# Later squares and scaling for the second prefix pass, and three first weight loads held behind x tiles

## The diff under test

For pass 1 alone (planned in prefix pass 0), the squares begin a beat later and stand 0.85 beats apart instead of 0.75, and the scalings begin 1.5 beats later and stand 0.5 beats apart instead of 0.55. With them move the sums of the squares (1.2 beats behind each square) and the RMS factor, from beat 12.75 to beat 15.25. On GpSimd's queue, the loads of weight blocks 5, 6 and 7 no longer follow the first five at once: they stand behind the constants (memsets and masks) and wait for x tiles 1, 4 and 7 of pass 1 to have landed. Blocks from 8 on stay behind them in the queue.

```diff
@@ def plan_prefix
-    plan_norm(pl, p + 1, b + 0.2, 0.75, b + 14.0, 0.55)
+    if p:
+        plan_norm(pl, p + 1, b + 0.2, 0.75, b + 14.0, 0.55)
+    else:
+        plan_norm(pl, p + 1, b + 1.2, 0.85, b + 15.5, 0.5)
@@ def gpsimd
-            for i in range(NSLOT):
+            for i in range(5):
                 if i < 2:
                     e.wait_ge(*at("xl15" if i else "xl6", 0))
                 load(i)
@@ behind the memsets and the masks
             e.memset(H[:], 0.0).then_inc(*on("const", "H"))
             e.memset(xdt[:], 0.0).then_inc(*on("const", "xdt"))
+            for i in range(5, NSLOT):
+                e.wait_ge(*at("xl%d" % (3 * i - 14), 1))
+                load(i)
             e.wait_ge(*at("wg0"))
```

## The program it belongs to

```python
h = rms_norm(x, norm_w[l])
proj = h @ w_in[l]                               # (b, s, IN_PROJ_DIM)
...
xbc = jax.nn.silu(causal_depthwise_conv(xbc, conv_w, conv_b))
...
y = ssd_chunked_scan(xs, dt, a, bm, cm) + d_skip[:, None] * xs
```

## Baseline

| | before |
|---|---|
| time, median (lowest to highest) | 3137.32 us (3137.24 to 3139.23) |
| span of the profiled execution, its slowest core | 3157.9 us |
| spans of its 8 cores | 3116.1 to 3157.9 us |
| PE busy (share of the span) | 3012.0 us (95%) |
| PEld | 1432.6 us (45%) |
| DVE | 1639.9 us (52%) |
| ACT | 1406.1 us (45%) |
| POOL | 441.3 us (14%) |

### One profiled run, no edit

The page is one execution under the profiler, slowest core; times in us unless marked ns, Lnnn a source line. Parts: engine busy times, 40 slices in busy tenths (PEclk is TensorE's granted clock), DMA queues, the critical chain, the costliest instruction groups (busy, mean ns, idle before and its releaser), DMA issues.

```text
span 3157.9 us, 49486 instructions; the slowest of 8 cores (3116.1 to 3157.9 us)
## 1 busy us (share of the span) xinstructions
PE 3012.0 (95%) x15646; PEld 1432.6 (45%) x15950; DVE 1639.9 (52%) x2590; ACT 1406.1 (45%) x2819; POOL 441.3 (14%) x828
## 2 busy tenths in 40 slices
PE   6999999999999989999999989999999899999997
PEld 2444444444444444444444434444444344444443
DVE  3887885666521346766221556764214556662114
ACT  5577655667411136566220356664111455761011
POOL 2111111111111111111111111111111111111111
PEclk9999999999999999999999999999999888999998
DMA  9988976989999989898999978989999877989996
GB/s 198 194 148 158 176 127 128 168 152 158 161 184 182 179 173 173 163 173 153 175 184 169 190 160 165 179 161 155 188 179 182 169 145 140 168 166 148 159 172 150
DMA packets 157836, 524.96 MB, mean 166 GB/s; under 512 B 17680, under 2 KB 17936, under 8 KB 153488
## 3 DMA queue, kind: packets, MB, share of 16 engines
q0 software_dynamic: 115344, 419.61, 79.2%
q1 hardware_dynamic: 42240, 102.17, 11.1%
HBM read 924.24 MB, written 17.04 MB: 298 GB/s over the span
## 4 chain that ended last, share of the span: by engine, by line
PE 61%; DVE 14%; ACT 9%; issue 8%; DMA 7%; SPq 1%; DVEq 1%; ACTq 0%; POOL 0%; POOLq 0%
PE ps L646 55%; DVE sb_cacc L1155 5%; PE ps L664 3%; DMA sb_ring<-wn 2%; DMA out<-sb_yac 2%; DMA sb_ybuf<-x_all 2%; ACT sb_dec L979 2%; ACT sb_e L969 1%; DVE sb_scT L1234 1%; ACT sb_cacc L878 1%; ACT L969 1%; ACT sb_dec L985 1%; DMA sb_dec<-acd 1%; SPq L506 1%; DVE sb_hT L1043 1%
## 5 line engine op out<-in xcount | busy, mean ns | idle before, releaser
L646 PE MATMUL ps<-sb_hT,sb_ring 128*128 128x512 bf16 x7745 | 1770.9, 383 | 26.5 <-ACT sb_gz L890 8.8
L646 PEld LDWEIGHTS ps<-sb_hT,sb_ring 128*128 128x128 bf16 x7936 | 773.3, 98 | 935.9 <-issue 87.8
L558 POOL DMA_DIRECT2D sb_ring<-wn x800 | 425.0, 533 | 2671.3 <-PE ps L646 2276.8
L1155 DVE SCALAR_TENSOR_TENSOR sb_cacc<-sb_xpre,sb_cols,sb_cacc 128x512 f32<-128x512 f32 x672 | 503.0, 750 | 261.0 <-ACT sb_cacc L878 212.5
L646 PE MATMUL ps<-sb_ybuf,sb_ring 128*128 128x512 bf16 x2010 | 450.3, 379 | 2.0
L1132 DVE TENSOR_TENSOR sb_dec<-sb_dec,ps 128x512 f32<-128x512 f32 x128 | 88.0, 687 | 596.9 <-PE ps L646 596.9
L646 PE MATMUL ps<-sb_vm,sb_ring 128*128 128x512 bf16 x1753 | 393.1, 380 | 2.3
L895 ACT ACTIVATE sb_dec<-ps,sb_cols 128x512 f32<-128x512 f32 x128 | 87.9, 687 | 689.1 <-PE ps L646 689.0
L646 PEld LDWEIGHTS ps<-sb_ybuf,sb_ring 128*128 128x128 bf16 x2048 | 200.1, 98 | 241.9
L646 PEld LDWEIGHTS ps<-sb_vm,sb_ring 128*128 128x128 bf16 x1792 | 174.3, 98 | 205.8 <-issue 2.3
L664 PE MATMUL ps<-sb_ring,sb_hT 128*128 128x512 bf16 x996 | 253.4, 407 | 12.0 <-DMA sb_ring<-wn 8.2
(11 more groups left out here) (189 smaller groups left out, 2254.1 us busy)
## 6 DMA issues: line engine op xcount, KB each, us to landing
sb_ring<-wn POOLq DMA_DIRECT2D x800, 512.0 KB, 8.8
sb_dec<-acd SPq DMA_DIRECT2D x32, 1024.0 KB, 10.1
sb_ybuf<-x_all SPq DMA_DIRECT2D x80, 256.0 KB, 15.5
sb_xt<-x_all SPq DMA_DIRECT2D x24, 256.0 KB, 9.2
out<-sb_e SPq DMA_DIRECT2D x24, 256.0 KB, 5.1
out<-sb_yac SPq DMA_DIRECT2D x24, 256.0 KB, 2.6
sb_gz<-x_all SPq DMA_DIRECT2D x16, 256.0 KB, 9.1
sb_cacc<-x_all SPq DMA_DIRECT2D x12, 256.0 KB, 6.8
```

The lines of the kernel that those rows point to most:

```text
L558: e.dma_start(out=ring[:, i % NSLOT, :], in_=wn[block_of(name, n)]).then_inc(*on("w%d" % (i % NSLOT), WEIGHTS[i], by=16))
L646: m = e.matmul(pb(b), lhsT=wv[:, kc, :], rhs=rhs[kc], start=(kc == 0), stop=(kc == 15))
L1155: e.scalar_tensor_tensor(out=cacc[:, m % NCA, :], in0=xpre[:, m % NCV, t:t + 512], scalar=cols[:, C_CW + 32 * t + ci:C_CW + 32 * t + ci + ...
```

## On the chip

Change in run time: -0.23%.

| | before | after |
|---|---|---|
| time, median in the same comparison | 3139.1 us | 3131.85 us (3127.51 to 3136.68) |
| ratio, 95% interval | | 0.9977 [0.9967, 0.9987] |
| span of the profiled execution, its slowest core | 3157.9 us (core 2) | 3128.1 us (core 4) |
| start of pass 1's first projection, over the 8 cores | 143.7 to 146.4 us, mean 145.1 | 133.3 to 137.8 us, mean 135.6 |
| the same on core 2 | 144.83 us | 137.68 us |

The kernel became faster by 7.2 us (0.0023 x 3139.1). Spans of single profiled executions scatter more than that, so their difference (29.8 us) is not the gain; the start of pass 1, which can be read on all cores, is the better ruler.

The account below looks back on a forecast made before the run. In pass 0 TensorE was taken to set the pace, held up by ScalarE waiting for x tiles. Waits of 7.6 us less 2.5 us given back on VectorE made about 5 us: 3132 us, between 3126 and 3139 us.

Parts of the forecast that it names:

- main term: Pass 0: TensorE's waits behind squares, 3.03 + 0.95 + 0.87 + 1.31, plus 1.47 for a slowed projection: 7.6 us, nearly all to go.
- The main cause: Pass 0: ScalarE, in fixed order, idles behind squares whose x tile has not come, 3.72 us before one, holding up TensorE.
- Holding should cost nothing: Pass 0 weight loads: no matmul waits for weights and blocks 5 to 7 are first read after 57 us; cost nothing.
- The part given back on VectorE: End of pass 0 and pass 1's first projection: scalings nearer the RMS factor and closer together on busy VectorE; 2 to 3 us.
- The rest is only shifted: The rest of the kernel: only shifted in time, with no term of its own in the sum.
- The way to the other side: VectorE a beat late ending pass 0, pass 2's later x tiles stalling ScalarE in pass 1: 3143 us; slower given 0.11.

## Review

### Why the prediction was right, and where its sizes were off

**The time.** 3132 us was predicted and 3131.85 us measured, with the kernel before at 3139.1 us beside it; the gain was 7.2 us and the forecast 5 us. No change beyond 0.2% had been given the larger chance (0.48 against 0.41); the measured 0.23% lies just past that bound, and its interval, 0.13% to 0.33%, on both sides of it. That 3132 us was met so closely is luck: the gain came out about 2 us larger than forecast, and the kernel before took 3139.1 us in the comparison instead of the 3137.32 us that the forecast started from. By the start of pass 1 the gain was 9.5 us: the main term was too small and the term for VectorE too large, and a cost of holding that was put at nothing went the other way.

**The main cause, right.** The prediction said that TensorE loses 7.6 us in pass 0 because ScalarE, which works in a fixed order, stands behind squares whose x tile has not landed. That is what the change removed: ScalarE's waits for tiles went from 17.1 to 21.5 us per core to none, TensorE's waits behind ScalarE went with them, the granted clock of the stretch from 80 to 100 us on the slowest core of each profile rose from 0.91 to 1.00, and pass 1 begins 7.15 us earlier on core 2 and 9.5 us earlier in the mean of the cores.

**The main term was too small.** With the tiles' loads left out altogether pass 1 began 12.5 us earlier in the mean, the most that could be won here. The 7.6 us were read on core 2, the slowest of the profile before, and the cores differ: TensorE's waits behind ScalarE were 6.4 to 9.8 us by core, without the clock's part. On core 2 itself the way from the first projection of pass 0 to that of pass 1 was 10.4 us shorter without the tiles' loads (116.35 against 105.91 us). The term had left out a wait of 0.42 us behind one more square, 0.99 us for VectorE and 0.74 us for the small weights sb_wdt, all absent in that trace: 7.6 + 0.42 + 0.99 + 0.74 = 9.8 us.

**Both parts, each enough.** The prediction put the cure down to both parts together. With only the three weight loads held the ratio was 0.9967 [0.9955, 0.9978], with only the later plan 0.9976 [0.9967, 0.9985], with both 0.9977 [0.9967, 0.9987]. They cure the same stall, so they do not add. Holding the loads brings the tiles in sooner: from 40 to 60 us the tiles' queue on core 0 moved 1.25 MB before, 3.05 MB with both parts and 3.40 MB with the hold alone. The later plan leaves the bytes as they were (1.28 MB) and the tiles late, with ScalarE still waiting up to 13.4 us, but it asks for them where TensorE hardly waits for ScalarE (0 to 0.7 us). Where ScalarE waited longest, VectorE fell behind it and TensorE waited 3.8 to 5.1 us for VectorE, against 1.3 us with the hold alone.

**"Holding should cost nothing" was wrong.** The step was that no matmul waits for its weights and that blocks 5 to 7 are read late enough. On core 4 block 5, let go at 41.8 us, came in time; blocks 6 and 7, let go at 51.5 and 54.5 us, came 0.87 and 0.52 us too late, and block 8, which stands behind them in the queue, 0.37 us. Over the cores these waits sum to 0 to 2.2 us, 0.9 us in the mean. The step looked at when the blocks are read and not at when tiles 4 and 7 would let their loads go: block 6 was issued at 51.48 us and its projection could begin at 61.89 us, 10 us later.

**The part given back on VectorE was right in kind, too large in size.** I put 2 to 3 us on scalings of the x tiles that stand too near the RMS factor they need. On the slowest core VectorE did wait 2.2 us for that factor with the change; in the kernel before and with the loads held alone it did not. TensorE's waits for VectorE at the end of pass 0 rose from 1.3 to 2.3 us to 2.5 us; with the old plan and the loads held they are 1.3 us on every core. So the later plan costs 1.2 us beside the hold, half of what I put. At the first projection of pass 1, where I had put the rest, the wait was 0.19 us on core 4. Pass 1 begins 1.2 us later in the mean with both parts than with the hold alone (135.6 against 134.4 us). That this shows in the time, 0.9977 against 0.9967, is likely but not settled, since the intervals overlap.

**"The rest is only shifted" held.** From pass 1 on TensorE's waits are nearly the same (7.3 us behind ScalarE's B tile, 3.0 us behind VectorE). Of the 9.5 us that the cores had gained in the mean at the start of pass 1, 8.6 us were left at the start of pass 3, and the measured 7.2 us, with an interval of 4.1 to 10.4 us, agrees with both. The way to the other side, a stall of pass 2's tiles in pass 1, did not come: waits behind squares there were 1.4 us instead of 1.1 us.

### What to carry to other kernels

When an engine that works in a fixed order waits for small loads, look at what else is in the DMA queues at that time. A prefetch that is not needed for a long time can be held until the loads that are needed soon have landed; what the hold costs is read from the waits for the held blocks and for those queued behind them. Or ask for the loads later, if the engine behind them has slack. The two cure the same wait, so try each alone before taking both; the second may bring only its own cost.

### What the runs showed of the hardware

While weights (software queue) and x tiles (hardware queue) were both on their way in the kernel before, the two queues moved 692 and 691 packets in 20 us, and so 2.52 and 1.25 MB written; with the later plan alone it was 710 and 705 packets, 2.59 and 1.28 MB. The share of bytes went by the length of a packet. The rate in the profile counts bytes written (a weight block is listed with 512 KB, half of its 1 MB in float32), so loads that convert float32 to bfloat16 show half of what they read: 241 GB/s with the change instead of 191 GB/s before, in that stretch, is 4.82 MB written instead of 3.83 MB, for an estimated 6.6 and 6.3 MB read.
